# A hierarchical mixture-of-experts encoder layer: tokens finished inside the expert loop instead of in a last pass

## The edit

The weights of the experts are put into another order on the host, so that step `l` takes an expert of group `l % 4`. A token's two experts are then never in neighbouring steps. `h` is stored to HBM as `acc_rows`. In the loop GpSimd fetches, for each expert, its tokens' rows of `acc_rows` to `yb`; VectorE adds the weighted result onto them; GpSimd scatters them back where the token has its second expert still to come. ScalarE sums their squares, GpSimd takes the root, VectorE applies it and the gain, and GpSimd scatters the rows whose second expert this was to the output. Each index out of bounds skips its row. The mixing weight and the mark of the last expert get into the table by a second one-hot product in float32. The last pass is gone.

```diff
+S_TOK = P + 1 + 2 * NT
+S_N = S_TOK + NT
...
-    y_dram = nc.dram_tensor("y_rows", (2 * T, D), f32).ap()
+    acc_dram = nc.dram_tensor("acc_rows", (T, D), f32).ap()
...
@@ sync
             def store_hn(t):
+                sp.wait_ge(h_set, NT + t + 1)
+                sp.dma_start(acc_rows[:, t, :], h[:, t, :]).then_inc(h_stored, 16)
                 sp.wait_ge(hn_set, t + 1)
                 sp.dma_start(hn_rows[:, t, :], hn[:, t % 2, :]).then_inc(hn_stored[t % 2], 16)
...
-            for t in range(NT):
-                sp.dma_start(y_pair[:, t, :, :], y_rows[:, t, :, :]).then_inc(yp_loaded[t], 16)
...
-            for t in range(NT):
-                wait_finished(sp, t)
-                sp.dma_start(out_rows[:, t, :], o_fin[:, t, :]).then_inc(out_stored, 16)
...
@@ scalar
+            def acc_square(m, pm):
+                act.wait_ge(acc_set, m + 1)
+                ge(act, acc_sq, m)
+                ge(act, fin_set, m - 1)
+                act.activation(junk_y[:], yb[:, pm, :], ACT.Square, accum_out=ss_y[:, pm:pm + 1]).then_inc(acc_sq, 1)
...
+                if l is None or l >= 2:
+                    acc_square(n - 2, ring(-2)[0])
                 if l != 0:
                     act.wait_ge(hid_tr, n)
...
+            act.wait_ge(in_slot_set, 2)
+            act.activation(in_slot_f[:], in_slot[:], ACT.Copy).then_inc(in_slot_f_set, 1)
             all_blocks(act, step)
...
@@ vector
-            def y_rows_out(n2, p2, k2):
-
-                dve.wait_ge(dn_done, n2 + 1)
-                ge(dve, y_out[p2], 16 * k2)
-                dve.tensor_copy(y_sb[:, p2, 0:512], bank[5][:, :])
-                dve.tensor_copy(y_sb[:, p2, 512:], bank[6][:, :]).then_inc(y_set, 1)
+            def accumulate(m, pm, km):
+
+                dve.wait_ge(dn_done, m + 1)
+                dve.wait_ge(w_set, m + 1)
+                dve.wait_ge(base_in[pm], 16 * (km + 1))
+                for half in range(2):
+                    part = yb[:, pm, 512 * half:512 * half + 512]
+                    last = dve.scalar_tensor_tensor(part, bank[5 + half][:, :], w_cur[:, pm:pm + 1], part, ALU.mult, ALU.add)
+                last.then_inc(acc_set, 1)
+
+            def finish(m, pm, po, last_use):
+
+                dve.wait_ge(y_rs, m + 1)
+                ge(dve, both_stored[last_use[0]], 32 * (last_use[1] + 1))
+                dve.scalar_tensor_tensor(of[:, po, :], yb[:, pm, :], ss_y[:, pm:pm + 1], g_fin[:], ALU.mult, ALU.mult).then_inc(fin_set, 1)
...
                 if l is None or l >= 2:
-                    y_rows_out(n - 2, p, k - 1)
+                    accumulate(n - 2, *ring(-2))
                 if more:
                     gu_lo_half(ring(1)[0], (p + 1) % 2, 0, n + 1)
+                if l is None or l >= 2:
+                    finish(n - 2, ring(-2)[0], p, ring(-4))
+                if more:
                     gu_lo_half(ring(1)[0], (p + 1) % 2, 1, n + 1)
                     xgT_low(n + 1)
...
@@ gpsimd
-            def scatter(e2, n2, p2, k2):
-
-                pool.wait_ge(y_set, n2 + 1)
-                ge(pool, y_out[p2], 16 * k2)
-                pool.tensor_tensor(idx_y[:, p2, :], slot_all[:, e2, 1:2], zero_i[:], ALU.add).then_inc(idxy_set, 1)
-                pool.wait_ge(idxy_set, n2 + 1)
+            def fetch_base(e2, m, pm, km):
+
+                ge(pool, both_stored[pm], 32 * km)
+                ge(pool, fin_set, m - RING + 1)
                 pool.sem_inc(idx_seen, 1)
-                pool.indirect_dma_start(y_dram, bass.IndirectOffsetOnAxis(ap=idx_y[:, p2, :], axis=0), y_sb[:, p2, :], None,
-                                        bounds_check=2 * T - 1, oob_is_err=False).then_inc(y_out[p2], 16)
+                pool.tensor_tensor(idx_y[:, pm, :], slot_all[:, e2, 0:3], zero_i[:].broadcast_to([P, 3]), ALU.add).then_inc(idxy_set, 1)
+                pool.tensor_tensor(w_cur[:, pm:pm + 1], slot_all[:, e2, 3:4].bitcast(f32), zero_i[:].bitcast(f32), ALU.add).then_inc(w_set, 1)
+                pool.wait_ge(idxy_set, m + 1)
+                pool.sem_inc(idx_seen, 1)
+                pool.indirect_dma_start(yb[:, pm, :], None, acc_dram, bass.IndirectOffsetOnAxis(ap=idx_y[:, pm, 0:1], axis=0),
+                                        bounds_check=T - 1, oob_is_err=False).then_inc(base_in[pm], 16)
+
+            def store_acc(m, pm):
+
+                pool.wait_ge(acc_set, m + 1)
+                pool.sem_inc(idx_seen, 1)
+                pool.indirect_dma_start(acc_dram, bass.IndirectOffsetOnAxis(ap=idx_y[:, pm, 1:2], axis=0), yb[:, pm, :], None,
+                                        bounds_check=T - 1, oob_is_err=False).then_inc(both_stored[pm], 16)
+
+            def store_fin(m, pm, po):
+
+                pool.wait_ge(acc_sq, m + 1)
+                pool.sem_inc(idx_seen, 1)
+                pool.tensor_scalar(ss_y[:, pm:pm + 1], ss_y[:, pm:pm + 1], 1.0 / D, EPS, ALU.mult, ALU.add).then_inc(y_mid, 1)
+                pool.wait_ge(y_mid, m + 1)
+                pool.tensor_tensor(ss_y[:, pm:pm + 1], ss_y[:, pm:pm + 1], half_neg[:, 0:1], ALU.pow).then_inc(y_rs, 1)
+                pool.wait_ge(fin_set, m + 1)
+                pool.sem_inc(idx_seen, 1)
+                pool.indirect_dma_start(out_dram, bass.IndirectOffsetOnAxis(ap=idx_y[:, pm, 2:3], axis=0), of[:, po, :], None,
+                                        bounds_check=T - 1, oob_is_err=False).then_inc(both_stored[pm], 16)
...
                 if l is None or l + 2 < NF:
                     pool.wait_ge(xg_tr, n + 1)
                     gather(e + 2, n + 2, p, k + 1)
...
+                    fetch_base(e, n, *ring(0))
                 if l is None or l >= 2:
-                    scatter(e - 2, n - 2, p, k - 1)
+                    store_acc(n - 2, ring(-2)[0])
+                    store_fin(n - 2, ring(-2)[0], p)
...
@@ tensor
+            def slot_weights():
+                pe.wait_ge(in_slot_f_set, 1)
+                pe.wait_ge(sel2_set, 4)
+                for c in range(2):
+                    for t in range(NT):
+                        last = pe.matmul(bank[7][:, 320:320 + 2 * NF], in_slot_f[:, c, t, :], sel2[:, c, t, :, :].rearrange("p a e -> p (a e)"),
+                                         start=(c == 0 and t == 0), stop=(c == 1 and t == NT - 1))
+                last.then_inc(table2_done, 1)
...
                 if l == 0:
                     x_T(n, p, k)
+                    if isinstance(n, int):
+                        slot_weights()
...
+    order = [l % NG * EPG + l // NG for l in range(NF)]
```

More of the change, by code:

```diff
@@ L76, in constants @@
     small[:, C_GRP:C_GRP + NF] = e // EPG - 100
-    small[:, C_SLOT:C_SLOT + NF] = e * CAP
+    small[:, C_SLOT:C_SLOT + NF] = (e % EPG * NG + e // EPG) * CAP
     small[:, C_IOTA4:C_IOTA4 + NG] = np.arange(NG)
@@ L117, in build @@
     x_rows = io["x"].rearrange("o (t p) n -> p (o t) n", p=P)
-    out_rows = out.rearrange("o (t p) n -> p (o t) n", p=P)
+    out_dram = out.rearrange("o t n -> (o t) n")
     hn_rows = hn_dram.rearrange("(t p) n -> p t n", p=P)
-    y_rows = y_dram.rearrange("(k t p) n -> p t k n", p=P, k=2)
+    acc_rows = acc_dram.rearrange("(t p) n -> p t n", p=P)
     ctx = ExitStack()
@@ L237, in build @@
         hidT = at("hidT", 150, [P, 2, P])
[L238 to L255, removed]
+        yb = at("yb", 36, [P, RING, D])
+        of = at("of", 52, [P, 2, D])
+        g_fin = at("g_fin", 60, [P, D])
+        in_slot_f = at("in_slot_f", 187, [P, 2, NT, P])
+        sel2 = at("sel2", 64, [P, 2, NT, 2, NF])
+        junk_y = at("junk_y", 187, [P, D])
+        slot_all = at("slot_all", 195, [P, NF, 4], u32)
+        slot_val = at("slot_val", 195.5, [P, NT, 2, 4], u32)
+        slot_f = at("slot_f", 195.75, [P, 2, NT])
+        slot_of = at("slot_of", 195.8125, [P, 2, NT], u32)
+        mix_w = at("mix_w", 195.875, [P, 2, NT])
+        fin2 = at("fin2", 195.9375, [P, 2, NT])
+        idx_x = at("idx_x", 196, [P, 2, 1], u32)
+        idx_y = at("idx_y", 196.03125, [P, RING, 3], u32)
+        w_cur = at("w_cur", 196.09375, [P, RING])
+        zero_i = at("zero_i", 196.21875, [P, 1], u32)
+        most = at("most", 196.125, [P, 2], f32)
+        most_i = at("most_i", 196.15625, [P, 2], i32)
+        ss_y = at("ss_y", 196.1875, [P, RING])
+        table = at("table", 196.25, [P, 4, NF])
+        ids2 = at("ids2", 196.75, [P, 2, NT])
+        rk2 = at("rk2", 196.8125, [P, 2, NT])
+        rk_i = at("rk_i", 196.875, [P, 2, NT], i32)
+        pos2 = at("pos2", 196.9375, [P, 2, NT])
         bank = [ctx.enter_context(nc.psum_tensor(f"bank{i}", [P, 512], f32)) for i in range(8)]
@@ L293, in build @@
         gu_loaded = [sem(f"gu_loaded{i}") for i in range(RING)]
-        dn_loaded = [sem(f"dn_loaded{i}") for i in range(RING)]
+        dn_loaded = x_loaded[0:RING]
         gu_hi_set, gu_lo_set = sem("gu_hi_set"), sem("gu_lo_set")
@@ L297, in build @@
         xg_in = [sem(f"xg_in{i}") for i in range(2)]
-        y_out = [sem(f"y_out{i}") for i in range(2)]
```

(96 more changed lines are left out.)

54 lines of the change are left out of this document (25 added, 29 removed).

## The computation

```python
hn = rmsnorm(h, norm_moe)
g_w, g_idx = lax.top_k(softmax(hn @ w_rc + b_rc), 1)          # one of 4 groups
fine_sel = fine logits of that group's 8 experts
f_val, f_idx = lax.top_k(fine_sel, 2)                         # two of the 8
f_w = jax.nn.softmax(f_val, axis=-1) * g_w
expert_id = g_idx * EXPERTS_PER_GROUP + f_idx
for e in range(N_EXPERTS):                                    # 32
    hdn = jax.nn.silu(hn @ w_gate[e]) * (hn @ w_up[e])        # 1024 -> 256
    y = y + combine[:, e:e + 1] * (hdn @ w_down[e])           # 256 -> 1024
out = rmsnorm(h + y, norm_final)
```

## Where the time went without the edit

| what | us |
|---|---|
| median of 3 runs (lowest to highest) | 952.12 (936.88 to 952.23) |
| the profiled execution, its own time | 934.85 |
| its span in the profile | 933.0 |
| TensorE busy | 827.5 (89%) |
| VectorE busy | 472.9 (51%) |
| ScalarE busy | 343.9 (37%) |
| GpSimd busy | 311.1 (33%) |
| all DMA | 168.71 MB, 181 GB/s over the span |

### One profiled run, no edit

The page is one execution under the profiler, slowest core; times in us unless marked ns, Lnnn a source line. Parts: engine busy times, 40 slices in busy tenths (PEclk is TensorE's granted clock), DMA queues, the critical chain, the costliest instruction groups (busy, mean ns, idle before and its releaser), DMA issues.

```text
span 933.0 us, 11018 instructions
## 1 busy us (share of the span) xinstructions
PE 827.5 (89%) x3945; PEld 626.4 (67%) x3945; DVE 472.9 (51%) x653; ACT 343.9 (37%) x539; POOL 311.1 (33%) x297
## 2 busy tenths in 40 slices
PE   3999999999799999999999549999999999999700
PEld 3887888997476666678888436677677677677400
DVE  5652001211422444446444665777776776776367
ACT  5312122001323456563122225545545545545122
POOL 4511110000223456542100133444444444444136
PEclk8999999998755899999999659999999999999955
DMA  9311110119510000012551755999999989995185
GB/s 326 104 46 46 46 45 1 46 48 215 115 34 1 24 17 19 23 57 80 160 220 63 287 185 210 355 372 370 363 356 369 367 337 374 359 352 229 49 342 224
DMA packets 46250, 168.71 MB, mean 181 GB/s; under 512 B 11350, under 2 KB 21755, under 8 KB 37628
## 3 DMA queue, kind: packets, MB, share of 16 engines
q1 hardware_dynamic: 36988, 151.31, 44.8%
q0 software_dynamic: 9216, 16.80, 5.0%
HBM read 157.32 MB, written 27.54 MB: 198 GB/s over the span
## 4 chain that ended last, share of the span: by engine, by line
PE 83%; DMA 6%; DVE 5%; SPq 2%; issue 2%; ACT 1%; POOL 0%; POOLq 0%; ACTq 0%; DVEq 0%
PE bank L356 16%; PE bank L358 16%; PE bank L357 16%; PE bank L1521 12%; PE bank L1356 6%; PE bank L1379 5%; PE bank L1364 4%; PE bank L1483 3%; DMA mask<-c_mask 2%; SPq L452 2%; PE bank L1450 1%; DVE fin L1103 1%; DMA y_pair<-y_rows 1%; DMA x_in<-x 1%; PE bank L1442 1%
## 5 line engine op out<-in xcount | busy, mean ns | idle before, releaser
L1058 DVE TENSOR_TENSOR gu_lo<-gu_raw,gu_hi 128x2048 fp32r<-128x2048 f32 x64 | 146.2, 2287 | 53.3 <-ACT gu_hi L728 53.2
L728 ACT ACTIVATE gu_hi<-gu_raw 128x2048 fp32r<-128x2048 f32 x64 | 122.3, 1914 | 0.0
L356 PE MATMUL bank<-gu_hi,xgT_hi 128*128 128x512 f32 x256 | 116.1, 454 | 4.0 <-DVE xgT_lo L1064 4.0
L1521 PE MATMUL bank<-dn_raw,hidT 128*128 128x512 f32 x256 | 115.2, 593 | 1.3 <-DVE y_sb L1072 1.3
L1163 POOL TENSOR_TENSOR bm<-mask,bias_g 128x384 f32<-128x384 f32 x64 | 58.8, 932 | 168.6 <-DMA mask<-c_mask 117.8
L358 PE MATMUL bank<-gu_hi,xgT_lo 128*128 128x512 f32 x256 | 102.1, 399 | 0.0
L357 PE MATMUL bank<-gu_lo,xgT_hi 128*128 128x512 f32 x256 | 101.9, 398 | 0.0
L1211 POOL TENSOR_TENSOR idx_y<-slot_all,zero_i 128x1 uint32<-128x1 uint32 x32 | 59.2, 1849 | 83.6 <-DVE y_sb L1072 83.6
L1521 PEld LDWEIGHTS bank<-dn_raw,hidT 128*128 128x128 f32 x256 | 46.2, 190 | 47.5 <-issue 47.4
L876 DVE CUSTOM_DVE_ANT_0 s_sb<-bank,bm 128x384 f32<-128x384 f32 x64 | 35.7, 557 | 82.6 <-PE bank L1356 64.8
L356 PE MATMUL bank<-xT_hi,w_hi 128*128 128x512 f32 x192 | 75.3, 392 | 1.0 <-DVE w_lo L792 1.0
(11 more groups left out here) (203 smaller groups left out, 1534.5 us busy)
## 6 DMA issues: line engine op xcount, KB each, us to landing
gu_raw<-w_gu SPq DMA_DIRECT2D x32, 2048.0 KB, 14.1
dn_raw<-w_dn SPq DMA_DIRECT2D x32, 1024.0 KB, 8.5
w_raw<-w_in SPq DMA_DIRECT2D x8, 1024.0 KB, 5.2
y_pair<-y_rows SPq DMA_DIRECT2D x8, 1024.0 KB, 13.5
x_in<-x SPq DMA_DIRECT2D x8, 512.0 KB, 9.5
vk<-v_rows SPq DMA_DIRECT2D x32, 128.0 KB, 4.4
wo_raw<-w_out SPq DMA_DIRECT2D x16, 256.0 KB, 2.9
x_res<-x SPq DMA_DIRECT2D x16, 256.0 KB, 3.5
```

Of the source, the lines that this page charges most:

```text
L356: pe.matmul(dst, hi, rhi, start=first, stop=False)
L728: act.activation(gu_hi[h_at][:, 4 * j:4 * j + 4, :], gu_raw[r][:, 4 * j:4 * j + 4, :], ACT.Copy).then_inc(gu_hi_set, 1)
L1058: dve.tensor_tensor(gu_lo[r][:, 4 * j:4 * j + 4, :], gu_raw[r][:, 4 * j:4 * j + 4, :], gu_hi[h_at][:, 4 * j:4 * j + 4, :].bitcast(f32), AL ...
L1521: last = pe.matmul(bank[5 + half][:, :], hidT[:, c, :], dn_raw[rp][:, c, cols_], start=(c == 0), stop=(c == 1))
```

## Measured

The kernel now needs 4.8% more time.

The change made the kernel slower: the time after is 1.048 times the time before, 95% interval 1.044 to 1.053. The runs behind that ratio took 982.26 and 983.52 us, against 936.88 and 938.07 us before (the median of all four runs after is 995.67 us). Both kernels also have slower executions, at a lower granted clock of TensorE, and the ratio leaves them out. The execution that the profile of after shows took 1022.27 us, since TensorE was granted a clock of 0.66 between 200 and 440 us, where a profile of before has 0.85, and reached its expert loop some 44 us late; only its loop and what follows are used here.

The account below looks back on a forecast made before the run. The prediction took GpSimd's queue, at 11.5 us a step against TensorE's 10.1, to bound the loop. It summed 937 - 39 (last pass) + 43 (loop) + 5 (ahead of the loop) = 946 us, range 906 to 985.

Parts of the forecast that it names:

- What bounds the loop, and that GpSimd would take it over: Expert loop: TensorE is busy 298.75 of 300 us before; after, GpSimd's longer step makes VectorE's next split late and TensorE wait.
- the size of GpSimd's step: Expert loop: GpSimd's issuing, waits and small operations sum to 11 to 12.5 us; 11.5 taken against 10.1, 43 us lost.
- The last pass: Behind the last product: 49 us of scatter landing, reload and arithmetic go, about 11 us stay, saving about 39 us.
- What was put ahead of the loop: Before the loop: the second table product and the store of h cost some 5 us.
- The rows fetched back: Expert loop: they add 0.26 MB to 3.7 MB a step on DMA engines that are nearly full.
- The other side: GpSimd's small operations mostly meet idle VectorE, its step stays under 10.1 us: about 905 us; faster by over 2%, chance 0.33.

## Review

### Why the prediction was wrong

**The measured cause.** The loop's step went from 10.1 to 12.7 us, 79.6 us over the 31 steps, and that is more than the 36.4 us that the last pass gave back. What sets the 12.7 us is GpSimd's serial queue: four indirect DMAs, five small operations and their waits add up to 12.74 us, closed to a ring by the root of the squares, for which VectorE waits 4.2 us a step and for whose product GpSimd in turn waits 2.2 us. TensorE gets its low part of the tokens late from VectorE and waits for it. With the added rows not moved (the sums and the output are then left out) the step stayed at 12.7 us and the time at 1.049 of before. With two index copies and their waits out of that queue (and its loop unrolled) it fell to 11.8 us and 1.017; with the gather put into the 2.2 us wait alone, to 11.9 us and 1.023. Both gains are smaller than what was taken out of the queue (3.8 and 2.2 us), since waits for landings and for TensorE's transposes came in its place.

**What bounds the loop, and that GpSimd would take it over.** The prediction had TensorE at 10.1 us a step before, GpSimd's queue above that after, and VectorE and TensorE waiting behind GpSimd's root. All three came so.

**The step that failed: the size of GpSimd's step.** The prediction summed 4 x 1.0 us for issuing, 4 x 0.8 us for waits, 1.3 us for VectorE's product and 2.5 to 4 us for small operations, 11 to 12.5 us in all, and then took 11.5 us, below the middle and without a row that spoke for it, which leaves 3.0 us for the small operations. Measured were 12.74 us, above the whole bracket. The term that was mis-sized is the issuing: it took 5.3 us and not 4.0, as the scatter of the finished rows falls beside VectorE's split and takes 2.2 us. The prediction had this delay for the small operations and not for the DMAs, though GpSimd runs both. These 1.3 us are the whole excess of 1.24 us over 11.5; the other terms nearly cancel. The wait for VectorE's product was 2.2 us and not 1.3, since 0.9 us lie between the end of that product and the scatter. The other waits were 1.9 us and not 3.2, as the store of the sums follows after 0.3 us and the scatter's own 0.9 us are in the 2.2. Together waits and gaps were 4.3 us where 4.5 were said. The small operations took 3.1 us, inside what was said. So a step lost 79.6/31 = 2.6 us where 1.4 were said, and the loop 79.6 us where 43 were said. That difference of 37 us is about the whole miss, 982.9 us (the runs behind the ratio) against 946 us.

**The last pass.** -39 us were said (49 less 11 is 38). Behind the last down product it was 51.5 us before and 11.9 us after, -39.6 us, and that step came out. From the last transposes on it is -36.4 us, since the last down product ends 21.3 us behind them where it ended 18.0 us behind them.

**What was put ahead of the loop.** 5 us were said for the second table product and the store of `h`. In four variants with the same work there, TensorE's first transposes came between 547.5 and 552.2 us, against 549.2 us before: -2 to +3 us.

**The rows fetched back.** The prediction named 0.26 MB more a step as a burden on DMA engines that were nearly full, and gave it no time of its own. On the kernel as it is the added rows cost nothing: without them the step was the same, and with the slower step the engines are 74% busy in the loop. They cost 1.2 us a step only where the chain is shortened (11.8 us with rows, 10.6 without).

**The other side.** The way to a faster kernel, that GpSimd's small operations fall where VectorE is idle and its step stays under 10.1 us, did not come. Of those operations only the copy of the three indices was delayed (1.96 us in place of 0.2), but even with it at 0.2 us the queue would be 11.0 us long. Only with the scatter of the finished rows at 1.0 us too would it come to 9.8 us (an estimate from the same rows), and then the landings stand behind it. That TensorE sets the loop again when both limits are gone was nearly seen: with neither index copies nor added rows the step was 10.6 us, and from 640 to 840 us TensorE was busy for 198.4 of 200 us.

### What to carry to other kernels

Before work is moved from a last pass into a loop, write down the whole queue of each in-order engine for one step, with the waits between its own instructions, and compare that sum with the step of the engine that sets the loop. An engine has less room than its busy share says: GpSimd was 45% busy in the loop before, but of a step of 10 us it waited for other engines only 3.5 us (2.2 for VectorE, 1.3 for TensorE), and at 62% it was full. If an engine waits for a product that itself waits for this engine, fill that wait with the next item's work; and look at what a shorter chain meets next, here the landing times of a DMA queue, before counting the gain.

### What the runs showed of the hardware

- A small operation of GpSimd that reads SBUF ends with VectorE's split (fp32, two operands in SBUF): 1.96 us from 764.02 us, beside a split from 763.65 to 765.94 us; otherwise 0.18 us. The Trainium skill, page "SBUF — State Buffer", section "Who interferes with whom", states that a VectorE instruction with two SBUF inputs contends with a GpSimd instruction that reads SBUF; the trace agrees.
- The issue of an indirect DMA by GpSimd is delayed too: the scatter of the finished rows took 2.23 us from 772.34 us, beside a split from 771.34 to 773.62 us, and 1.06 us when that split was moved elsewhere. It ends about 1 us behind the split and not with it. The same section explains a probe in which `tensor_tensor` did not stall DMAs by the write interface that making descriptors needs (it calls this inferred). For indirect DMAs the measurement here decides: they are delayed.
- Four indirect DMAs a step landed in 7 to 11 us at a step of 12.7 us, and in 13 to 20 us at one of 11.8 us, while the DMA engines were 80% and 85% busy. With the gather first they landed in 10 to 12 us at 11.9 us and 86%, so neither the step nor the share of the engines alone tells the landing.
- In the loop of after TensorE stood still for 1.8 us in a step and its granted clock was 0.94, where it had been 0.98 from 549 to 863 us before; the granted clock was 0.50, the lower level of 1.2 GHz, from 788 to 790 us, behind a wait that ended at 787.7 us, with products 0.43 us apart, and 1.00, the level of 2.4 GHz, from 792 us, with 0.23 us. Behind the wait of 2.43 us before that it had stayed at 1.00. With VectorE's last operation put late it stood still for 2.2 us in a step, in two shorter waits, and from 620 to 900 us was granted 1.00 (0.95 in the kernel after), yet the step was 12.6 us. So the clock did not set the time of the loop.
